# Shared expert's up-projection moved beside the first two rare batches, the first gather moved directly behind the slot matrix, 28 instead of 24 rare experts

**Trace summary.** One profiled execution on the slowest core, in us unless ns is written; L12 is line 12 of the kernel. 1 busy time (PEld: TensorE's weight loads), 2 busy tenths in 40 slices (PEclk: granted clock), 3 DMA queues, 4 the chain that ended last, 5 costly groups with the idle time before them and its releaser, 6 DMA issues.

```text
span 605.2 us, 9982 instructions
## 1 busy us (share of the span) xinstructions
PE 582.0 (96%) x3970; PEld 265.5 (44%) x3970; DVE 243.3 (40%) x639; ACT 146.8 (24%) x318; POOL 18.5 (3%) x65
## 2 busy tenths in 40 slices
PE   9999999999999999999879999999999999999795
PEld 6455565555543443443433434343443434343322
DVE  5999753468633133134223232322232314132122
ACT  6953763132320110211110202020211112110101
POOL 4001120000000000000000000000000000000000
PEclk9999999999999999999999999999999999999999
DMA  8963577994599999999999999999999999999995
GB/s 316 428 272 125 68 230 292 420 369 155 176 385 422 433 419 393 427 427 421 427 430 422 421 427 425 428 419 427 424 428 419 429 423 430 419 429 422 425 407 211
DMA packets 30110, 224.98 MB, mean 372 GB/s; under 512 B 6752, under 2 KB 7264, under 8 KB 12896
## 3 DMA queue, kind: packets, MB, share of 16 engines
q1 hardware_dynamic: 29344, 223.17, 90.4%
q10 hardware_dynamic: 720, 1.18, 0.6%
HBM read 222.11 MB, written 1.05 MB: 369 GB/s over the span
## 4 chain that ended last, share of the span: by engine, by line
PE 86%; DMA 8%; DVE 2%; ACT 1%; issue 1%; SPq 1%; DVEq 0%; ACTq 0%
PE bank L733 83%; DMA wreg<-in_e_w 4%; DMA ring<-in_e_w 4%; PE bank L1130 2%; SPq L406 1%; DVE wreg L1522 1%; PE bank L1157 1%; ACT wreg L1265 0%; PE bank L780 0%; PE bank L968 0%; PE bank L828 0%; DVE wreg L1806 0%; ACT wreg L1449 0%; DVE reg_ab L1525 0%; DVE reg_d L1525 0%
## 5 line engine op out<-in xcount | busy, mean ns | idle before, releaser
L733 PE MATMUL bank<-ring,wreg 128*32 128x512 f32 (+2 forms) x1272 | 249.9, 595 | 4.0 <-DMA wreg<-in_e_w 3.6
L733 PE MATMUL bank<-wreg 128*32 128x512 f32 (+5 forms) x445 | 145.4, 587 | 0.1
L733 PEld LDWEIGHTS bank<-ring,wreg 128*32 128x32 f32 (+1 forms) x1272 | 71.2, 119 | 111.6 <-issue 108.0
L1522 DVE TENSOR_TENSOR wreg<-wreg,bank 128x256 f32<-128x256 f32 x28 | 11.8, 422 | 166.1 <-ACT wreg L1449 166.1
L733 PE MATMUL bank<-wreg,reg_ab 128*128 128x512 f32 (+1 forms) x192 | 75.4, 543 | 0.0
L733 PE MATMUL bank<-reg_ab,wreg 128*64 128x512 f32 (+2 forms) x192 | 70.8, 559 | 0.9 <-DVE reg_ab L1754 0.9
L733 PE MATMUL bank<-reg_d 128*128 128x512 f32 (+1 forms) x140 | 63.5, 592 | 2.9 <-DVE reg_d L1955 2.9
L1265 ACT ACTIVATE reg_d<-bank 128x512 f32<-128x512 f32 (+2 forms) x47 | 22.2, 473 | 162.2 <-PE bank L733 98.5
L733 PE MATMUL bank<-side,wreg 128*32 128x512 f32 (+2 forms) x150 | 59.2, 590 | 2.3 <-DMA ring<-in_e_w 2.3
L1522 DVE TENSOR_TENSOR acc<-acc,bank 128x512 f32<-128x512 f32 (+1 forms) x70 | 47.0, 673 | 29.7 <-PE bank L733 28.7
L1449 ACT ACTIVATE wreg<-bank 128x256 f32<-128x256 f32 x28 | 10.7, 383 | 185.3 <-PE bank L733 185.3
(11 more groups left out here) (206 smaller groups left out, 391.4 us busy)
## 6 DMA issues: line engine op xcount, KB each, us to landing
ring<-in_e_w SPq DMA_DIRECT2D x36, 2048.0 KB, 20.2
ring<-in_e_w SPq DMA_DIRECT2D x46, 1024.0 KB, 19.1
wreg<-in_e_w SPq DMA_DIRECT2D x14, 2048.0 KB, 21.8
reg_ab<-in_e_w SPq DMA_DIRECT2D x8, 2048.0 KB, 21.3
wreg<-in_e_w SPq DMA_DIRECT2D x12, 1024.0 KB, 15.5
side<-in_e_w SPq DMA_DIRECT2D x9, 1024.0 KB, 17.9
wreg<-in_w_in SPq DMA_DIRECT2D x2, 2048.0 KB, 24.6
wreg<-in_w_out SPq DMA_DIRECT2D x1, 4096.0 KB, 12.7
```

The source lines that it names most:

```text
L733: return nc.tensor.matmul(out_, lhsT, rhs, start=start, stop=stop, **kw)
L1522: return nc.vector.tensor_tensor(out_, a, b, op)
```

**Timings so far.**

| | us |
|---|---|
| median of 3 runs (607.19 to 607.44) | 607.33 |
| the profiled execution: its own time | 607.07 |
| its span (first to last instruction) | 605.2 |
| PE busy | 582.0 (96%) |
| PE weight load | 265.5 (44%) |
| DVE busy | 243.3 (40%) |
| ACT busy | 146.8 (24%) |
| read from HBM | 222.11 MB |

**Computes.**

```python
h = h + mixed @ w_out                        # mixer's output, 256 x 1024
ht = rms_norm(h, g_ffn)
scores = sigmoid(ht @ w_router)              # 64 experts in 8 groups
grp_score = sum(top_k(grp, 2)[0]); grp_idx = top_k(grp_score, 4)   # 4 groups stay
idx = top_k(where(group stays, scores + bias, -inf), 8)[1]
gate = scores[idx] / sum(scores[idx]) * 2.5
routed = sum over idx of gate * (silu(ht @ e_w1[e]) * (ht @ e_w3[e])) @ e_w2[e]   # width 256
shared = (silu(ht @ s_w1) * (ht @ s_w3)) @ s_w2
out = h + routed + shared
```

**Change tried.**

- The shared expert's up-projection leaves the routing stage. It is done from gathered rows: while batch 2 and batch 3 (rare, with 128 of 256 columns of `xTg` free) are gathered, PE also multiplies `parts` by a bf16 identity (`ident_b`, 3 products for each of 8 slices) and gets the 128 tokens of one half; `shared_up(0)` and its turning stand in batch 2, `shared_up(1)` in batch 3. The weights `sh13` are loaded behind `up_done` 3 into room 4, which is free until batch 4's time; expert `EB + 1` is loaded whole into room 4 where `sh13` was loaded before.
- Behind the slot matrix PE goes straight on to `gather_first`; ACT alone copies the gathered slices; batch 0 is written out as `first_batch`. In the places where PE had the shared expert, `keep_awake` does 8 products with no use.
- `turn_y` stands one half of `project_attention(0)` earlier.
- On DVE the scaling of `hs` moves to ACT, the root's steps are woven among the copies, and the group mask is applied with one `min` instead of two products and a sum.
- `N_SMALL` is 28: seven rare batches, six plain ones in place of seven; all rooms of the tables shift by one. `N_WARM` is 15 instead of 18.

```diff
-N_SMALL = 24
+N_SMALL = 28
-FIRST_BATCHES = ("plain", "plain", "small", "small", "wide", "small", "small", "wide") + ("plain",) * 5
+FIRST_BATCHES = ("plain", "plain", "small", "small", "wide", "small", "small", "wide", "small") + ("plain",) * 4
+SHARED_AT, SHARED_BESIDE = 4, (2, 3)
-N_WARM = 18
+N_WARM = 15
...
-            step(ts(gmask, rk1, float(TOPG), ALU.is_lt))
-            step(ts(rk1, gmask, -1.0, ALU.add, BIG, ALU.mult))
+            step(ts(lim, rk1, TOPG - 0.5, ALU.subtract, -LIMIT, ALU.mult))
-            step(tt(s4, b4, gmask.unsqueeze(3).to_broadcast([128, 2, NG, GE]), ALU.mult))
-            step(tt(s4, s4, rk1.unsqueeze(3).to_broadcast([128, 2, NG, GE]), ALU.add))
+            step(tt(s4, b4, lim.unsqueeze(3).to_broadcast([128, 2, NG, GE]), ALU.min))
...
+            def shared_up(a, ks):
+                if a == 0:
+                    pe.wait_ge(S["sh_in"], 32)
+                else:
+                    pe.wait_ge(S["sh_actT"], 1)
+                for k in ks:
+                    last = mm(ps[1][:, :], xTg[:, k, 128:256], sh13[:, k, :], k == 0, k == KT - 1)
...
+                if sh is not None:
+                    shared_up(sh, range(0, 2))
+                    turn(it, 0, 2)
+                    shared_up(sh, range(2, KT))
```

More of the change, by code:

```diff
@@ L101, in build @@
         reg_d = sb("reg_d", 2304)
[L102 removed]
+        side = sb("side", 3880)
         ident = sb("ident", 128)
@@ L491, in _ @@
             wides = listed(0, 2)
[L492 to L496, removed]
+            load13(3, wides[0])
+            load13(6, wides[1])
             load2(4, wides[0])
@@ L977, in router_logits, with keep_awake @@
                 last.then_inc(S["lg_done"], 1)
-            def shared_up(a, ks):
-                for k in ks:
-                    last = mm(ps[a][:, :], hT[:, k, 128 * a:128 * a + 128], sh13[:, k, :], k == 0, k == KT - 1)
-                if k == KT - 1:
-                    last.then_inc(S["sh_up"], 1)
-                elif a == 1 and k in (3, 5):
-                    last.then_inc(S["sh_part"], 1)
+            def keep_awake(n):
+                for _ in range(n):
+                    mm(ps[3][:, :], ident[:, :], w_out[:, 0, 0:512])
             project_state(0, 0)
@@ L1200, in down_and_combine_last, with batch @@
                 combine_columns(2)
-            def batch(before, kind="plain", was="plain", then="plain", shared=False, loads=None, end=None):
+            def batch(before, kind="plain", was="plain", then="plain", shared=False, loads=None, end=None, sh=None, next_sh=None):
                 it = 0 if before is None else before + 1
@@ L1469, in slots_out, with batch @@
                 copy(PT[:, 0, :], ps[6][:, 0:128]).then_inc(S["gm_act"], 1)
-            def batch(it, kind="plain", then="plain"):
+            def batch(it, kind="plain", then="plain", sh=None, next_sh=None):
                 by = 2 if kind == "small" else 1
@@ L1494, in batch @@
                     y_out(it, 1)
-            batch(0)
+            silu(0, 0)
+            slots_out(0)
+            silu(0, 1)
+            turned(0, 0)
+            gathered(1, 0)
+            turned(0, 1)
+            y_out(0, 0)
+            gathered(1, 1)
+            y_out(0, 1)
             act.wait_ge(S["route_ready"], 1)
@@ L1861, in _ @@
             dve.wait_ge(S["slots_ready"], 1)
-            place(0, 0)
+            for a in range(2):
+                last = tt(P0[:, a], iota.unsqueeze(1).to_broadcast([128, EB, SLOTS]),
+                          pos[:, a, 0:EB].unsqueeze(2).to_broadcast([128, EB, SLOTS]), ALU.is_equal)
+            last.then_inc(S["P_ready"], 1)
             c = slice(0, E)
@@ L1968, in add_batch, with batch @@
                     tt(part, part, ps[2 + c][:, :], ALU.add).then_inc(S["acc_added"], 1)
-            def batch(before, kind="plain", then="plain", at=None):
+            def batch(before, kind="plain", then="plain", at=None, sh=None, next_sh=None):
                 it = 0 if before is None else before + 1
```

425 lines of the change are left out of this document (240 added, 185 removed).

**Estimate beforehand.** The prediction took the stream of expert weights, standing at SP's wait for `down_done` 6, to bound the kernel. PE's terms to batch 2's end, -0.6 - 0.9 - 0.2 - 4.4 + 1.3 + 7.2 = +2.4 us, gave 609.7 us, range 605.5 to 611.4.

**Outcome.** The kernel now needs 0.51% more time.

| | us |
|---|---|
| median after, 4 runs (610.4 to 611.41) | 611.18 |
| median before, 4 runs (607.19 to 607.45) | 607.38 |
| ratio, and its 95% interval | 1.0051 (1.0036 to 1.0066) |
| the profiled execution after: its own time, its span | 610.4, 608.7 |

The change makes the kernel 0.5% slower by the ratio (3.1 us, between 2.2 and 4.0); in the profiled executions it costs 3.3 us (607.07 to 610.4), in the medians of four runs each 3.8. The reading starts where the prediction started, at the page's row of GB/s, here with the row of TensorE's granted clock above it (tenths of full speed).

The account below looks back on a forecast made before the run.

Parts of the forecast that it names:

- What bounds the kernel: Behind the routing: the DMA stream of expert weights, about 424 GB/s, ends the kernel; time is won only where it stands.
- Is the queue empty: At SP's wait for `down_done` 6: issued loads run out at 230.1 or 232.6 us, and the stream stands 3 to 5.
- Slot matrix to batch 0: From positions and counts ready to batch 0's first product: 10.1 us become 5.7, -4.4 us.
- Batch 1: PE in batch 1: 24 more bf16 products, +1.3 us (to +1.7).
- Batch 2: PE in batch 2: shared expert's products, identity for batch 3 and shared turning, less covered waits, +7.2 us (6.5 to 8.2).
- `turn_y`: Before the routing: PE's 0.94 us wait for DVE's copy covered by half of `project_attention(0)`, -0.9 us (0 to -1.0).
- Warm-up: Kernel start: 6 records fewer, first weights landing before PE wants them, -0.6 us (0 to -1.2).
- Mask: DVE's group mask in the routing: four operations become two, with woven copies and moved `hs` scaling, -0.2 us (+0.4 to -0.6).
- The clock falls in the routing: PE's waits before mask and slots lower its granted clock; batch 2 ends 1.7 us later, 611.4 us; chance 0.08.
- The queue never runs dry: Batch 2 ends 3 to 5 us sooner than summed, the stream runs through: -1.8 us, 605.5; chance 0.18.
- in between: Batch 2 ends 1 to 3 us earlier than summed, the two effects cancel: 607.5 us; chance 0.17.
- the gather does not come earlier: ACT's added work holds batch 0, only 1.7 us won ahead of +8.5: +6.8 us, 614.1; chance 0.05.

Follow-up runs that it names:

- experiment 1: Kernel after, with the first two wide experts' up parts loaded ahead of SP's wait for `down_done` 6: ratio 0.9994 to the kernel before.
- experiment 3: Kernel after without the load of the shared expert's up weights `sh13` (2.1 MB), its products kept: ratio 1.0047 to the kernel before.
- experiment 4: Kernel after with four idle 128x512 products (3.4 us of PE) added in batch 2 ahead of its `down`: ratio 1.0112 to the kernel before.
- experiment 5: Kernel after with four idle 128x512 products (3.4 us of PE) added in batch 3, not batch 2: ratio 1.0047 to the kernel before.
- experiment 7: Kernel after with 18 warm-up products instead of 15 and `turn_y` back in its old place: ratio 1.0078 to the kernel before.
- experiment 9: Kernel after, unchanged, run again 12 times beside the kernel before: ratio 1.0047, spans of 608.3 to 608.6 us and 609.8 to 610.6 us.
- experiment 10: Kernel after with more idle products where PE waits in the routing: ratio 1.004 to the kernel before, median 610.84 us.
- experiment 11: Kernel after with experiment 1's load order, batch 0's gathers 2 and 3 ahead of its downs, and experiment 10's idle products: ratio 0.9982 to the kernel before.
- experiment 8: Kernel after with experiment 1's load order and experiment 4's idle products in batch 2: ratio 1.0023 to the kernel before.
- experiment 12: Experiment 8 with two more loads (rooms 5 and 0) placed ahead of SP's wait for `up_done` 12: ratio 1.0043 to the kernel before.
- experiment 6: Kernel after with batch 0's gathers 2 and 3 ahead of both its downs: ratio 1.0046 to the kernel before.

**Why the prediction was right.**

The forecast of 609.7 us had the sign, the mechanism and the place right; the time came out 1.5 us higher, at 611.18 (of it 0.1 is the kernel before, 607.38 and not 607.33). That is inside the range of 605.5 to 611.4, but 0.2 above the 608.5 to 611.0 that the forecast gave itself; the range held it only because it reached up to the clock's rival.

- *What bounds the kernel.* Experiments 1, 3, 4 and 5 together leave only the stream and SP's wait: order alone wins 3.2 us, bytes alone nothing, 3.4 us of PE cost 4.0 ahead of the wait and nothing behind it, each to within 1 us.
- *Is the queue empty.* Forecast: it runs out at 230.1 to 232.6, and the stream stands 3 to 5 us. It stood 4.9, between 230 and 240. The wait ended at 234.80, where 233 to 234.5 was given, and the stream came 3.5 us later to its end, where 2 to 3 was given.
- *Slot matrix to batch 0*, -4.4: -4.3. *Batch 1*, +1.3: +1.3. *Batch 2*, +7.2: +7.2 (from 19.13 to 26.37 us). *`turn_y`*, -0.9: -0.97 (the glu's products start 1.60 us sooner, and PE was 0.63 ahead at 74 us).
- *Warm-up*, -0.6: -0.73 at the first product (8.17 to 7.44), of which 0.63 are left at 74 us. The number is right by luck. The prediction had the first weights land before PE wants them; PE wanted them 1.09 us before they came, so their landing set the start. And in experiment 7 18 products cost nothing against 15. The sum took one execution's start for a constant.
- *Mask*, -0.2: 0. Both edits ahead of it had given 1.6 us, and the counts are ready 1.6 us sooner, no more.
- *Batch 0 itself*, which the sum had as unchanged: +0.7 (26.89 to 27.58 us). The change puts its first `down` ahead of gathers 2 and 3, and that was not among the edits that I costed. This and the mask are the terms that were mis-sized: with what was measured for each, -0.63 - 0.97 + 0 - 4.3 + 1.3 + 0.7 + 7.2, the sum is +3.3, and SP's wait shows +3.4.
- *The clock falls in the routing*, a rival at 0.08 and 1.7 us. Of the 1.4 us by which the median (+3.8) passed the forecast (+2.4), 0.9 are the two terms. The other 0.5 are open: the profiled execution, whose clock stayed at 1.00 in the routing, has +3.3 and the ratio +3.1, so they lie within the spread of four runs, and of these only one has the upper group's clock (0.986). That the clock can fall there was given too low a chance: seven of the 12 runs of experiment 9 lie in the upper group. The argument against it, two waits of 1 us that left the clock at 1.00, was from a place where PE was otherwise busy. Here two waits of 1.03 and 0.78 us follow each other within 2.5 us. That the groups are this fall is argued from the profiled executions, the groups' clocks and experiment 10; the trace of experiment 9 is one of its lower group, and none of the upper was read. The four traces with the fall are all of kernels with the idle products of the delay, which come 80 us later in the program; whether the program or the execution decides is open. The Trainium skill (TensorE: Matmul & The Clock Gate, "HAM oscillation") describes a clock halved by PE's waits of some 3 to 5 us for DMA. Here the waits were shorter, 1.03 and 0.78 us for DVE, and the clock fell behind them in four traces and not in five.
- *The queue never runs dry*, *in between*, and *the gather does not come earlier*: none of them happened in the changed kernel (the first one's middle was also mis-summed: half way between -0.3 and -2.8 lies -1.55, 605.8, and not -1.8); experiments 1 and 11 are the first of them, made by hand, at 607.9 and 607.3 us.

**What to carry to other kernels.**

When transfers bound a kernel and an in-order queue issues them, the time is lost where that queue waits for an engine with nothing left behind it; work is priced by which side of such a wait it lies on, and here the same 3.4 us cost 4.0 on one and nothing on the other. Before a queue is reordered, look for what moves behind the moved load, and for the next wait: a stream that no longer stands arrives there earlier. And an engine's idle time that was filled by real work before a change may cost clock after it, in some executions only; so look at how the runs are spread beside their median.

**What was not expected of the hardware.**

- The granted clock fell to 0.50 behind PE's waits of 1.03 and 0.78 us for DVE, in the traces of experiments 4, 5, 8 and 12, and stayed at 1.00 in those of the kernel after and of experiments 1, 3, 6 and 9, with the same instructions up to there. From the first turning to batch 0's first product these four took 7.16 to 7.33 us where the kernel after took 5.83: 1.3 to 1.5 us.
- At the start the same warm-up products run at 0.21 us a record and then at half of that, from another time on in each execution. In the kernel after this comes some 3 us after the first one (30 records in 5.09 us), in experiment 9 not within the thirty (6.43 us). The granted clock reads 1.00 throughout, so its row does not show the start's slow part. The Trainium skill (TensorE: Matmul & The Clock Gate, Part 1, on the HAM clock gate) says that the number of slow products at a start varies from run to run; the runs here agree.
- In experiment 1 the stream ends 3.3 us before that of the kernel after, but the profiled span is only 2.2 shorter. The last 60 records of PE in its chain take 9.33 us at a granted clock that falls once more while PE waits for the last weights:

```profile
590.00:595.00 5.00, 2.61 (x22) 0.93 (x18) 0.42 (x1) 0.77 (x2) 0.00 (x0) 0.92 0.95 358
595.00:600.00 5.00, 5.00 (x36) 1.88 (x32) 0.90 (x2) 0.98 (x2) 0.00 (x0) 0.74 0.20 75
```

Whether idle products there would give the difference back was not tried.
